# A decoder layer on eight cores: the loads of the mixer's output weights wait for the transposes of k

### What is the reference?

```python
q, f, i, g, v = split(h @ w_in)          # 512 columns each, 2048 tokens
forget = lb + (1 - lb) * sigmoid(f);  key = 1 - forget
o = chunk_scan(silu(q), key, i, log(forget))     # 4 heads of 128, state 128 x 128 a head
o = o * rsqrt(mean(o ** 2) + eps) * gnorm * silu(g)
p = pool(v)                                      # causal means over 2, 4, 8, 16 tokens
return concat([o, p]) @ w_out                    # w_out is 1024 x 1024
```

### Which lines change?

GpSimd waits for both of the first window's k transposes before each load of `wmo`, and the loads stand at 459.1 and 459.2 in the planned order, both ahead of the loads of gain and shift. VectorE's scaling of `wmo` stands 7 us later in the planned order, at 493.0 and 494.0, ahead of the mask of the second tile (494.8).

```diff
@@ mix_load_pool @@
             for nh in range(2):
-                yield F1E + 22.0 + 7.0 * nh
+                yield t_w(0) + MIXW["kt"] + MIXW["kt_h"] + 2.0 + 0.1 * nh
+                for hp in range(2):
+                    e.wait_ge(sem(f"m_kt{hp}"), 16)
                 e.dma_start(out=wmo[:, nh]...
@@ mix_gnorm_dve @@
             for nh in range(2):
-                yield t_tile(0) + 6.0 + nh
+                yield t_tile(0) + 13.0 + nh
```

### Where does the old version spend its time?

How to read it: one execution, slowest core, us unless ns; L and a number is a source line. 1 busy time by engine, 2 the same in 40 slices (tenths; PEclk the granted TensorE clock), 3 DMA queues, 4 the chain that set the end, 5 groups by cost and what they waited for, 6 DMA issues and landing times.

```text
span 1268.0 us, 22874 instructions; the slowest of 8 cores (1262.4 to 1268.0 us)
## 1 busy us (share of the span) xinstructions
PE 1234.5 (97%) x6394; PEld 589.4 (46%) x6394; DVE 867.7 (68%) x1381; ACT 482.9 (38%) x1002; POOL 291.0 (23%) x475
## 2 busy tenths in 40 slices
PE   8999999998999999999999989999999999999995
PEld 5444445554544444444444444444444444444442
DVE  2877555555655566388888898766676686667786
ACT  2445511145554005546354544433211234445222
POOL 1353210010000102132324342221211242000143
PEclk8999999999999999999999999999999999999998
DMA  8899999598785873653568679868797333555231
GB/s 183 119 145 152 163 220 223 121 155 142 149 151 130 196 185 101 156 100 107 124 170 239 175 180 223 186 123 180 141 139 160 105 114 82 87 93 88 67 126 74
DMA packets 116887, 183.04 MB, mean 144 GB/s; under 512 B 71072, under 2 KB 75168, under 8 KB 114208
## 3 DMA queue, kind: packets, MB, share of 16 engines
q0 software_dynamic: 25632, 88.68, 41.5%
q1 hardware_dynamic: 90560, 91.32, 26.0%
q10 hardware_dynamic: 576, 1.57, 0.3%
HBM read 202.45 MB, written 39.39 MB: 191 GB/s over the span
## 4 chain that ended last, share of the span: by engine, by line
PE 83%; DVE 5%; DMA 5%; issue 4%; ACT 1%; POOL 1%; DVEq 0%; SPq 0%; ACTq 0%; POOLq 0%
PE ps L589 27%; PE ps L1179 27%; PE ps L1308 12%; PE ps L1426 7%; PE ps L2216 4%; PE ps L2332 3%; DMA k2s<-arena 3%; DMA arena<-arena 1%; PE ps L597 1%; PE ps L1030 1%; DMA arena<-wf_in 1%; DVE arena L713 0%; DVE arena L1376 0%; DVE arena L759 0%; DVE arena L858 0%
## 5 line engine op out<-in xcount | busy, mean ns | idle before, releaser
L589 PE MATMUL ps<-arena 128*128 128x512 bf16 (+2 forms) x2112 | 431.5, 358 | 0.0
L1179 PE MATMUL ps<-arena 128*128 128x512 bf16 x1680 | 371.9, 379 | 4.3 <-ACT arena L1212 3.5
L589 PEld LDWEIGHTS ps<-arena 128*128 128x128 bf16 x2112 | 199.5, 98 | 214.0 <-issue 3.4
L1179 PEld LDWEIGHTS ps<-arena 128*128 128x128 bf16 x1680 | 163.4, 98 | 197.0 <-issue 7.5
L1308 PE MATMUL ps<-arena 128*128 128x512 bf16 x704 | 154.9, 379 | 0.0
L1557 POOL DMA_DIRECT2D arena<-wf_in x87 | 47.2, 544 | 392.8 <-PE ps L1179 239.9
L1426 PE MATMUL ps<-arena 128*128 128x512 bf16 (+1 forms) x627 | 134.2, 375 | 0.2 <-DVE arena L1463 0.2
L853 DVE SCALAR_TENSOR_TENSOR arena<-arena 128x1024 f32<-128x1024 f32 x62 | 80.1, 1293 | 44.2 <-POOL arena L788 44.0
L1308 PEld LDWEIGHTS ps<-arena 128*128 128x128 bf16 x704 | 68.6, 98 | 80.4
L713 DVE SCALAR_TENSOR_TENSOR arena<-arena,ps 128x512 f32<-128x512 f32 x96 | 65.4, 682 | 57.6 <-PE ps L1308 41.6
L1426 PEld LDWEIGHTS ps<-arena 128*128 128x128 bf16 x627 | 61.0, 98 | 73.1 <-issue 2.6
(11 more groups left out here) (181 smaller groups left out, 1349.9 us busy)
## 6 DMA issues: line engine op xcount, KB each, us to landing
arena<-wf_in POOLq DMA_DIRECT2D x87, 512.0 KB, 8.1
resid<-arena SPq DMA_DIRECT2D x48, 512.0 KB, 4.5
arena<-resid SPq DMA_DIRECT2D x48, 512.0 KB, 4.2
arena<-wf_out POOLq DMA_DIRECT2D x44, 256.0 KB, 9.1
arena<-x SPq DMA_DIRECT2D x17, 512.0 KB, 7.8
out<-arena SPq DMA_DIRECT2D x14, 512.0 KB, 2.8
arena<-lngb POOLq DMA_DIRECT2D x12, 512.0 KB, 9.6
arena<-wmi POOLq DMA_DIRECT2D x4, 1024.0 KB, 14.4
```

The lines of the kernel that those rows point to most:

```text
L589: ins = e.matmul(out, l, r, start=(i == 0), stop=(i == n - 1))
L1179: ins = e.matmul(ps(key), left[:, k, :], right[:, k, :], start=(k == 0 and name in ("sP1", "sP7")), stop=(k == 3), skip_group_check=True)
```

### How fast was the old version?

| | |
|---|---|
| median of 3 runs (lowest to highest) | 1409.39 us (1275.96 to 1442.1) |
| the profiled execution's own time | 1269.54 us |
| its span, slowest core (all cores) | 1268.0 us (1262.4 to 1268.0) |
| granted TensorE clock, all cores | 0.992 to 0.995 |
| busy: PE, DVE, ACT, POOL | 97%, 68%, 38%, 23% of the span |
| chain that ended last | PE 83%, DVE 5%, DMA 5%, issue 4% |

### What was predicted before the run?

The prediction took TensorE, busy 97% of the span, as the bound. Taking 2.92 us off and putting 0 to 2 us back gained some 2 us from a median of 1409.39, giving 1407 us, range 1262 to 1440.

### What happened to the run time?

Run time stayed within half a per cent, down by 0.25%.

| | before | after |
|---|---|---|
| median of 20 runs | 1272.07 us | 1268.47 us |
| the profiled execution's own span, slowest core | 1268.0 us | 1267.2 us |
| spans of all cores | 1262.4 to 1268.0 us | 1259.1 to 1267.2 us |

The ratio of the times is 0.9975, with a 95% interval of 0.9965 to 0.9986: the kernel became 0.25% faster, some 3.2 us. That is within 2%. A few runs of either kernel are disturbed (up to 1511 us) and left out of the ratio; two of the first three runs of before were such runs, and so their median, 1409.39 us, lies 137 us above that of all 20.

A forecast was written before the change was run, and what follows sets the result against it.

The forecast's parts named there:

- the direction: Whole kernel: some 2 us or 0.15% gained; chance 0.94 of staying within 2%, 0.03 each of faster or slower.
- the level: Whole kernel: predicted median 1407 us, from three earlier times between 1275.96 and 1442.1 with median 1409.39.
- The mechanism: First state product: transposes of k, put ahead of both weight loads, land before TensorE needs them, closing its 2.92 us gap.
- The landing times: Mixer: transposes of k down near 509 to 511 us, output weights at 525 to 527, VectorE's scaling done at 527 to 529.
- the sum: Whole kernel: 2.92 us off for the closed gap, 0 to 2 us back for VectorE's lateness, some 2 us gained.
- The first output product stayed fed: First output product, at 534.35 us or 531.4 without the gap: scaled weights ready before it, at 527 to 529.
- TensorE has other products queued ahead: Next mask on VectorE: one or two us late behind the scaling, with other TensorE products queued ahead of what needs it.
- The way to the other side: Delayed weight loads take 18 us or more, hold VectorE 5 us past its slots; kernel about 3 us slower, at 1412.

### Why was the prediction right on the direction, wrong on the level, and one term short?

- **The mechanism was right.** The prediction said that TensorE's one gap in this stretch, 2.92 us at the first state product, came from the transposes of k being held up by the loads of the output weights, and that a wait would close it. The slowest transpose fell from 17.9 to 5.3 us on the slowest cores and the gap is gone on all eight. With both loads moved ahead in the order but without the wait, the transposes took 17.4 to 20.2 us and the ratio to the kernel before was 0.9995 (interval 0.9981 to 1.0010): what works is that the loads start behind the transposes. With only VectorE's scaling moved and the loads as before, the ratio was 0.9998.
- **The landing times were near.** They are counted here from the issue of the first transpose, at 503.01 us before and 500.93 after on the slowest cores (7 and 5). The forecast had the transposes down 6 to 8 us behind it; GpSimd's wait ended 6.2 us behind it. It had the weights there at 22 to 24 us and the scaling done at 24 to 26; the second half of the scaling started at 24.6 and ended at 25.4. Two sizes in it were off and partly cancelled: the second load took 17.7 us, where the sum used 13.8, the middle of the two loads before (11.5 and 16.0), and only the second half of the scaling, 0.76 us, stood behind the last landing, where the sum had all 2.20 us. The first output product stayed fed, as forecast.
- **The step that failed is the level.** The predicted median, 1407 us, was the median of three runs, 1409.39, less 2 us. Those three spread over 166 us, while the profiled execution, on the same page, took 1269.54 us. The median of 20 runs is 1272.07 us before and 1268.47 us after: taking 1409 as the kernel's usual time missed by 137 us, some 40 times the effect under study. The range, 1262 to 1440, held the time only by being too wide to say anything.
- **A term of the sum is missing: TensorE's clock behind the gap.** The sum took 2.92 us off and put 0 to 2 us back, which made some 2 us or 0.15%. Over the eight cores the gap was 3.66 us and 1.94 came back, so the net, 1.72 us, came out near 2 partly by luck: 2.92 was the smallest gap of the eight, and what came back was at the top of what was allowed. But 7 of 8 cores also ran part of the next slices at 1.2 GHz after the gap, and only one did so after the change. That cost 1.3 to 2.5 us on each, 1.7 us on most: the 24 projections behind the gap took 7.03 us there and 5.34 us at the high clock. Keeping TensorE busy in the gap with 16 products that nothing reads, and changing nothing else, held all eight cores at the high clock and gave 0.9982 (0.9966 to 0.9997). On core 1 the clock was 1.00 before the gap of 4.11 us, 0.72 over the 6 us slice from 520 us that holds its end, and 1.00 again in the slice of unbroken work that follows. In the Trainium skill, "TensorE: Matmul & The Clock Gate", section "What's actually happening", the throttled clock is the default and activity releases it; these traces agree. The clock term is 3.07 less 1.72, or 1.35 us, near half of what the stretch gained. The trace of before showed it: on its slowest core the granted clock over 520 to 526 us, right behind the gap, was 0.76. The whole kernel's times alone could not have shown the missing term: 0.25% was measured, with an interval of 0.14 to 0.35% that holds the 0.15% forecast.
- **"TensorE has other products queued ahead" was wrong.** The prediction had VectorE stand at the scaling and reach the second tile's mask one or two us late, and took that as mostly covered. After the change the mask came 10.9 to 12.3 us behind the first score product, against 9.0 with the scaling put behind the mask, so 1.9 to 3.3 us late, and TensorE was idle for 0.90 to 2.31 us in front of that tile's scan output.
- **The way to the other side was real.** The prediction's rival had late weight loads hold VectorE for 5 us and cost 3 us in all. With the change, but the loads of the next norm's gain and shift left ahead of GpSimd's wait, the gap in front of the second tile's scan output grew to a mean of 5.89 us and the ratio to 1.0031 (1.0011 to 1.0052), 3.9 us slower than before.

The main cause of the measured outcome: the transposes of k no longer run beside 5 MB of loads, so they land 12 to 14 us sooner; TensorE's idle time in the stretch falls by 1.72 us, and what the low clock costs it there by another 1.35 us. Together that is 3.07 us; the whole kernel gained some 3.2 us, with an interval of 1.8 to 4.5 us. That a gain in this stretch carries on whole to the end is not shown: with the scaling put behind the mask the stretch was another 2.3 us shorter and the ratio stayed at 0.9976. Not settled either is what holds the second transpose's issue on SyncE for 12 us and more while the loads are in flight.

### What carries over to other kernels?

When a small transfer on the path takes several times its own median, look for large loads in flight beside it and let those wait, including loads that come next on the same engine; then ask which in-order engine now stands at their arrival, and what queues behind it there. Price a gap of TensorE of 3 us or so as the gap plus what the low clock costs in the rows behind it, here 1.7 us on most cores. And take the level of a time from runs that agree with each other and with the profiled execution, not from a median of three that spread over 13%.

### What did the runs show of the hardware?

- A DMA transpose of 128x1024 bf16 from on-chip memory to on-chip memory lands in 3.0 to 3.3 us at best. The slowest of a core's eight landed in 4.9 to 6.6 us where the loads of the output weights and of the next norm's gain and shift waited for it, in 7.4 to 11.3 us with 1 MB of these loads started beside it, and in 17.4 to 20.2 us with all 5 MB. The longest issue of a transpose on SyncE took 1.3 to 2.4 us, 2.8 to 4.5 us and 11.9 to 14.9 us in these three cases.
- The transposes are issued by SyncE and the loads by GpSimd; the different queue protects nothing. "DMA: Bandwidth & Descriptors" of the Trainium skill, section "Issuing engines are not separate DMA queues", says that the transfers of all issuing engines run on the same DMA engines and interleave; the traces agree in that GpSimd's loads hold up SyncE's transposes, 17.9 us against 5.3.
- The loads, by contrast, are hardly slowed by the transposes: issued back to back, the two weight loads took 8.7 to 19.6 us with the transposes beside them, and 10.5 to 17.7 us behind them.
- Of 8 gaps of 2.9 to 4.5 us before the change, 7 were followed by a stretch at 1.2 GHz, of 8 gaps of 0.9 to 2.3 us after it, 1 (there a gap of 2.31 us cost the clock where one of 2.24 us did not). Over the two kernels and the four variants with such a gap on every core, the clock fell behind none of the 10 gaps up to 2.24 us, behind 9 of 12 between 2.31 and 3.14 us, and behind all 26 of 3.27 us and more. With the gap filled with products (0 to 1.16 us left idle), no core fell.
- Work that no one reads, 3.5 us of it, made the kernel 0.18% faster (interval 0.03 to 0.34%), as it took the place of idle time and kept the clock.
